# A feed-forward up product as seven block products, with activations and residual kept in DRAM

**Profiler page.** The page is one execution under the profiler, slowest core; times in us unless marked ns, Lnnn a source line. Parts: engine busy times, 40 slices in busy tenths (PEclk is TensorE's granted clock), DMA queues, the critical chain, the costliest instruction groups (busy, mean ns, idle before and its releaser), DMA issues. The chain is left out here.

```text
span 1677.9 us, 26605 instructions
## 1 busy us (share of the span) xinstructions
PE 1626.8 (97%) x9742; PEld 1504.6 (90%) x9742; DVE 1150.2 (69%) x1657; ACT 609.4 (36%) x1541; POOL 104.4 (6%) x80
## 2 busy tenths in 40 slices
PE   7999999998999999999999999999999999999998
PEld 6988887887987999999989999999999999999996
DVE  5579799798797234455567676676766667676677
ACT  5546546446445244211144231312313123131224
POOL 0000000000000223333320000000000000000000
PEclk9999999999999999999999999999999999999999
DMA  6320310401322522633222110211102012020102
GB/s 192 86 76 20 96 58 20 128 26 38 105 78 84 173 88 92 229 104 103 80 62 74 40 51 26 63 38 50 50 25 63 25 50 63 25 63 15 60 13 109
DMA packets 145799, 119.16 MB, mean 71 GB/s; under 512 B 6747, under 2 KB 130111, under 8 KB 145720
## 3 DMA queue, kind: packets, MB, share of 16 engines
q1 hardware_dynamic: 145720, 118.09, 22.7%
HBM read 95.57 MB, written 22.50 MB: 70 GB/s over the span
## 5 line engine op out<-in xcount | busy, mean ns | idle before, releaser
L1696 PE MATMUL bank<-h2hi,whi 128*128 128x368 f32 (+1 forms) x1056 | 346.2, 328 | 2.3 <-PEq L1702 2.3
L1696 PE MATMUL bank<-h2hi,wlo 128*128 128x368 f32 (+1 forms) x1056 | 346.0, 328 | 0.0
L1696 PE MATMUL bank<-h2lo,whi 128*128 128x368 f32 (+1 forms) x1056 | 345.4, 327 | 0.0
L1473 DVE TENSOR_TENSOR x<-bank,x 128x512 f32<-128x512 f32 x240 | 160.5, 688 | 148.3 <-PE bank L1463 143.3
L1463 PE MATMUL bank<-whi,mlh 128*128 128x512 f32 x608 | 218.1, 390 | 2.2 <-PEq L1483 1.2
L1696 PEld LDWEIGHTS bank<-h2hi,whi 128*128 128x128 f32 x1056 | 198.7, 188 | 2.8 <-issue 2.4
L1696 PEld LDWEIGHTS bank<-h2lo,whi 128*128 128x128 f32 x1056 | 198.8, 188 | 0.4
L1696 PEld LDWEIGHTS bank<-h2hi,wlo 128*128 128x128 f32 x1056 | 198.7, 188 | 0.0
L837 DVE SCALAR_TENSOR_TENSOR c_sb<-u,dww,c_sb 128x1118 f32<-128x1118 f32 x120 | 165.8, 1382 | 2.6
L1463 PEld LDWEIGHTS bank<-whi,mlh 128*128 128x128 f32 x608 | 114.2, 188 | 26.1 <-issue 3.0
L1463 PE MATMUL bank<-w5hi,mlh 128*128 128x512 f32 x352 | 136.9, 389 | 0.0
(11 more groups left out here) (223 smaller groups left out, 3238.4 us busy)
## 6 DMA issues: line engine op xcount, KB each, us to landing
wraw<-in_w_up SPq DMA_DIRECT2D x88, 256.0 KB, 3.2
wraw<-in_w_in SPq DMA_DIRECT2D x30, 512.0 KB, 4.9
wraw<-in_w_down SPq DMA_DIRECT2D x44, 256.0 KB, 2.8
scr_gate<-gst SPq DMA_DIRECT2D x11, 544.0 KB, 4.5
gch<-scr_gate SPq DMA_DIRECT2D x16, 368.0 KB, 3.9
xt<-in_x_prompt SPq DMA_DIRECT2D x8, 512.0 KB, 5.1
kpast<-in_cache_sb_k SPq DMA_DIRECT2D x16, 256.0 KB, 5.4
wraw<-in_w_out SPq DMA_DIRECT2D x16, 256.0 KB, 2.8
```

Source lines behind the costliest of these rows:

```text
L1473: dve.tensor_tensor(y, bank[banks[d % len(banks)]][:, :], y, ALU.add).then_inc(down_ev, 1)
L1696: mm = pe.matmul(bank[(3 * tau + c) % 4][:, 0:c1_ - c0], w[:, ws], x[:, k, c0:c1_], start=(k == 0 and n == 0), stop=(k == KT - 1 and n == 2))
```

**Timings so far.**

- time, median of 3: 1674.48 us (1673.59 to 1676.36)
- the profiled execution's own time: 1679.71 us
- its span: 1677.9 us
- TensorE busy: 1626.8 us, 97% of the span
- VectorE busy: 1150.2 us, 69%
- ScalarE busy: 609.4 us, 36%
- GpSimd busy: 104.4 us, 6%
- mean granted TensorE clock: 0.994 of full speed
- DMA, mean: 71 GB/s

**Computes.**

```python
x = x + (sigmoid(g_attn) * a + sigmoid(g_conv) * c) @ w_out          # here x is "x1"
up, new_ffn = causal_dwconv(rmsnorm(x, norm2_g) @ w_up, ffn_buf, ffn_dw_w, ffn_dw_b)   # D -> 2F, width 3
gate, val = jnp.split(up, 2, axis=-1)
x = x + (silu(gate) * val) @ w_down                                  # F -> D
y = rmsnorm(x, final_g)
```

**Patch.** Each pair of a gate tile and a value tile of w_up (128 columns each) and the 1024 features are taken as a 2x2 block matrix, and the 1024 prompt tokens with the features as another: tokens of tiles 0 to 3 and 4 to 7 are the two column halves. The product is made by seven block products (Winograd's form of Strassen's scheme) of 512 features x 512 columns in place of eight; GpSimd makes four sums of weight blocks for each pair and four sums of activation blocks once; partial sums are copied from PSUM by ScalarE (`snapshot`) and added by VectorE (`c11`, `c22`, `c12`). The 64 sample tokens are multiplied in plain FP32 from the raw weights (`sample_product`). The gated activations of each pair go to DRAM (`scr["g"]`), x1 goes there too (`scr["x1"]`) and comes back. After all 22 pairs the down product runs as three passes of three token tiles over 22 row blocks of w_down, accumulating in PSUM over all 22; w_down is loaded and split three times, and x1 is added once per tile. Loops are unrolled. The h2 stage takes the token tiles in the order 0, 4, 1, 5, ... and makes seven transposed combinations for each pair of token tiles.

```diff
+        def weight_sums(pool, i, raw):
+
+            if i == 0:
+                pool.wait_ge(raw4[0][0], 32 * (2 * NI - 1))
+                pool.wait_ge(raw4[0][1], 32 * (2 * NI - 1))
+            else:
+                pool.wait_ge(raw5_in[i % 2], 64 * (i // 2 + i % 2))
+                pool.wait_ge(lo_w, 5 * i)
+            a11, a12, a21, a22 = raw[:, 0, 0:512], raw[:, 0, 512:D], raw[:, 1, 0:512], raw[:, 1, 512:D]
+            s2, s1, s3, s4 = (stemp[:, x, :] for x in range(4))
+            pool.tensor_tensor(s1, a21, a22, ALU.add).then_inc(s_done, 1)
+            pool.tensor_tensor(s3, a11, a21, ALU.subtract).then_inc(s_done, 1)
+            pool.wait_ge(s_done, 4 * i + 1)
+            pool.tensor_tensor(s2, s1, a11, ALU.subtract).then_inc(s_done, 1)
+            pool.wait_ge(s_done, 4 * i + 3)
+            pool.tensor_tensor(s4, a12, s2, ALU.subtract).then_inc(s_done, 1)
+
+        HI_OPS = [(0, 2, lambda raw: raw[:, 0, :]),
+                  (2, 2, lambda raw: stemp[:, 0:2, :].rearrange("p x n -> p (x n)")),
+                  (4, 1, lambda raw: stemp[:, 2, :]),
+                  (5, 1, lambda raw: raw[:, 1, 512:D]),
+                  (6, 1, lambda raw: stemp[:, 3, :])]
...
+            def _(pool):
+                def lo_pair0(n):
+                    u, wide, src = HI_OPS[n]
+                    pool.wait_ge(hi_w, n + 1)
+                    pool.tensor_tensor(unit(wlo, u, wide), src(wraw), unit(whi, u, wide).bitcast(F32), ALU.subtract).then_inc(lo_w, 1)
+
+                def combos(j):
+                    a_, b_ = xn[:, (2 * j) % 4, :], xn[:, (2 * j + 1) % 4, :]
+                    pool.wait_ge(s5["xn5_done"], 2 * j + 2)
+                    if j:
+                        pool.wait_ge(s5["xt5_ready"], 7 * (j - 1) + 6)
+                    pool.tensor_tensor(tt[:, 0, :], b_[:, 0:512], a_[:, 0:512], ALU.subtract).then_inc(s5["t_done"], 1)
+                    pool.wait_ge(s5["t_done"], 4 * j + 1)
+                    pool.tensor_tensor(b_[:, 0:512], b_[:, 512:D], b_[:, 0:512], ALU.subtract).then_inc(s5["t_done"], 1)
+                    pool.tensor_tensor(tt[:, 1, :], b_[:, 512:D], tt[:, 0, :], ALU.subtract).then_inc(s5["t_done"], 1)
+                    pool.wait_ge(s5["t_done"], 4 * j + 3)
+                    pool.wait_ge(s5["xt5_ready"], 7 * j + 2)
+                    pool.tensor_tensor(a_[:, 512:D], a_[:, 512:D], tt[:, 1, :], ALU.subtract).then_inc(s5["t_done"], 1)
+
+                lo_pair0(0)
+                lo_pair0(1)
+                combos(0)
+                lo_pair0(2)
+                combos(1)
+                lo_pair0(3)
+                combos(2)
+                combos(3)
+                lo_pair0(4)
...
+                def hi_unit(j, m):
+                    n = 7 * j + m
+                    act.wait_ge(s5["xt5_ready"], n + 1)
+                    if UNITS5[m] == "T3":
+                        act.wait_ge(x1_out[j], 32)
+                    act.activation(combo_tile(UNITS5[m], 0, j), bank[n % 6][:, :], ACT.Copy).then_inc(s5["h2_hi"], 1)
...
+                def lo_unit(j, m):
+                    n = 7 * j + m
+                    dve.wait_ge(s5["h2_hi"], n + 1)
+                    dve.tensor_tensor(combo_tile(UNITS5[m], 1, j), bank[n % 6][:, :],
+                                      combo_tile(UNITS5[m], 0, j).bitcast(F32), ALU.subtract).then_inc(s5["h2_lo"], 1)
...
+                dve.wait_ge(s5["gain_in"], 16)
+                norm(0)
+                norm(1)
+                for j in range(4):
+                    add(4 * j + 4)
+                    add(4 * j + 5)
+                    lo_unit(j, 0)
+                    lo_unit(j, 1)
+                    add(4 * j + 6)
+                    lo_unit(j, 2)
+                    add(4 * j + 7)
+                    lo_unit(j, 3)
+                    norm(2 * j + 2)
+                    lo_unit(j, 4)
+                    lo_unit(j, 5)
+                    if j < 3:
+                        norm(2 * j + 3)
+                    lo_unit(j, 6)
...
+                down(4)
+                down(5)
+                for j in range(4):
+                    down(4 * j + 6)
+                    turn(j, 0)
+                    turn(j, 1)
+                    down(4 * j + 7)
+                    turn(j, 2)
+                    turn(j, 3)
+                    turn(j, 4)
+                    down(4 * j + 8)
+                    turn(j, 5)
+                    turn(j, 6)
+                    down(4 * j + 9)
+                pe.wait_ge(s5["xn5_done"], NT)
+                pe.wait_ge(s5["h2_lo"], 23)
...
+            PRODUCTS = [("P1", 0, "B11", 0, 1), ("P2", 1, "B21", 1, 1), ("P6", 2, "T2", 0, 2), ("P5", 3, "T1", 2, 2),
+                        ("P7", 4, "T3", 0, 3), None, ("P4", 5, "T4", 0, 4), ("P3", 6, "B22", 2, 5)]
...
+                def load_step(n):
+                    q, k = step_of(n)
+                    if n < 2:
+                        sp.wait_ge(lo_w, 5 * (NF - 2) + 4)
+                        sp.wait_ge(pr_done, 8 * (NF - 2) + 6)
+                    else:
+                        sp.wait_ge(lo5, 2 * n - 2)
+                    rows_ = w_down[:, k, :]
+                    for h in range(2):
+                        sp.dma_start(wraw[:, n % 2, 512 * h:512 * h + 512], rows_[:, 512 * h:512 * h + 512]).then_inc(step_in[n % 2], 16)
+                    sp.wait_ge(g_out, 32 * (k + 1) if q == 0 else 32 * NF)
+                    sp.dma_start(graw[:, n % 2, 0:gcols(q)], scr["g"][k, :, 384 * q:384 * q + gcols(q)]).then_inc(step_in[n % 2], 16)
+
+                def load_back():
+                    sp.wait_ge(pr_done, 8 * NF)
+                    sp.dma_start(fgain[:, :], a["final_g"].rearrange("(a n) -> a n", a=1).to_broadcast([P, D])).then_inc(back_in, 16)
+                    for h in range(2):
+                        sp.dma_start(x1[:, 4 * h:4 * h + 4, :], scr["x1"][4 * h:4 * h + 4].rearrange("t p n -> p t n")).then_inc(back_in, 16)
+                    sp.dma_start(x1s[0:DEC, :], scr["x1"][NT - 1, 0:DEC, :]).then_inc(back_in, 16)
...
+                def snapshot(i, x):
+                    act.wait_ge(pr_done, 8 * i + (1, 3, 5)[x])
+                    if i:
+                        act.wait_ge(cadd, 3 * (i - 1) + (1, 3, 2)[x])
+                    act.activation(snap[x][:, :], bank[4 * (i % 2)][:, :], ACT.Copy).then_inc(snap_ev, 1)
...
+                def step_hi(n):
+                    q, _ = step_of(n)
+                    act.wait_ge(step_in[n % 2], 48 * (n // 2 + 1))
+                    if n >= 5:
+                        act.wait_ge(dk_done, n - 4)
+                    elif n:
+                        act.wait_ge(pr_done, 8 * (NF - 1) + (0, 2, 4, 7, 8)[n])
+                    act.activation(whi[:, w_of5[n % 5], :], wraw[:, n % 2, :], ACT.Copy).then_inc(hi5, 1)
+                    if n >= 3:
+                        act.wait_ge(dk_done, n - 2)
+                    act.activation(gk[:, n % 3, 0:gcols(q)], graw[:, n % 2, 0:gcols(q)], ACT.Copy).then_inc(hi5, 1)
...
+                def c11(i):
+                    dve.wait_ge(pr_done, 8 * i + 2)
+                    dve.wait_ge(snap_ev, 3 * i + 1)
+                    if i:
+                        dve.wait_ge(cv_done, 2 * i - 1)
+                    dve.tensor_tensor(up[:, 0, 2:HALF + 2], bank[4 * (i % 2) + 1][:, :], snap[0][:, :], ALU.add).then_inc(cadd, 1)
+
+                def c22(i):
+                    dve.wait_ge(pr_done, 8 * i + 4)
+                    dve.wait_ge(snap_ev, 3 * i + 3)
+                    if i:
+                        dve.wait_ge(cv_done, 2 * i)
+                        dve.wait_ge(up_tail, 2 * i)
+                    dve.tensor_tensor(up[:, 1, HALF + 2:SEQ + 2], bank[4 * (i % 2) + 2][:, :], snap[2][:, :], ALU.add).then_inc(cadd, 1)
+
+                def c12(i):
+                    dve.wait_ge(pr_done, 8 * i + 8)
+                    dve.wait_ge(snap_ev, 3 * i + 2)
+                    if i:
+                        dve.wait_ge(up_tail, 2 * i)
+                    dve.tensor_tensor(up[:, 0, HALF + 2:SEQ + 2], bank[4 * (i % 2) + 2][:, :], snap[1][:, :], ALU.add).then_inc(cadd, 1)
+
+                def conv(i, x):
+                    tile, n, dst = NF * x + i, UPC - 2, (cvg, cvv)[x][:, 0:UPC - 2]
+                    if x == 0:
+                        dve.wait_ge(cadd, 3 * i + 3)
+                        if i:
+                            dve.wait_ge(g_done, i)
+                    else:
+                        dve.wait_ge(c21_ev, i + 1)
+                        if i:
+                            dve.wait_ge(g_out, 32 * i)
+                    dve.wait_ge(up_state, i + 1)
+                    dve.wait_ge(smp_ev, i + 1)
...
+                for i in range(NF):
+                    if i:
+                        c12(i - 1)
+                        conv(i - 1, 0)
+                        weights_lo(i, 3)
+                        weights_lo(i, 4)
+                    c11(i)
+                    if i:
+                        conv(i - 1, 1)
```

(221 more changed lines are left out.)

701 lines of the change are left out of this document (340 added, 361 removed).

**Estimate beforehand.** TensorE was taken to bound the feed-forward part: 61 us saved in the up product, less 36 us (h2 stage about 18, reload about 10, clock and bank waits perhaps 8), gives 25 us gained: 1649 us, range 1628 to 1688.

**Effect.** The kernel now needs 2.5% more time.

The changed kernel took 1716.77 us (median of 4, 1714.97 to 1721.0) against 1675.42 us (median of 4) for the kernel before: a ratio of 1.0251, 95% interval 1.0229 to 1.0274. That is outside the predicted range.

A forecast was written before the change was run, and what follows sets the result against it.

The forecast's parts named there:

- 21 us are saved, not 61: Up product: some 523 us of matmuls become 22 pairs of 21 us, 462 us, so 61 us less.
- 19.35 us a pair, not 19.0: Up product: each of 22 pairs needs 7 x 12 matmuls of 512 columns, 19.0 us.
- some 10 us, not 18: Between up and down: reload about 10 us of idle TensorE, clock and bank waits perhaps 8 us more.
- 16 short FP32 matmuls take about 2 us.: Sample group in each pair: 16 short FP32 matmuls take about 2 us, from FP32 transposes at 8.5 us for 64.
- The h2 stage ends about 18 us later.: Stage before the up product: all of h2 must finish first, with VectorE's evictions, additions, norms and GpSimd; about 18 us later.
- VectorE needs 16 to 18 us a pair and stays under TensorE.: Up product: VectorE's additions, passes, products and weight rest take some 16 to 18 us a pair, just under TensorE.
- The reload makes about 10 us of idle TensorE.: Between up and down: the 4.4 MB reload stands ahead of the next weights, about 10 us of idle TensorE.
- The down product keeps its 259 us.: Down product: it keeps its 1144 matmuls, 259 us; its additions into x1 weren't limiting.
- The strongest other side: Down product: 7 us loads make each of 66 steps 5 us, time near 1720 us; slower overall had 0.20.

**Why the prediction was wrong.**

The forecast was 25 us faster; the kernel became 41 us slower. **The main cause is the sample group's product in plain FP32.** Its 16 matmuls of 64 columns in each pair take 3.48 us of TensorE, 76.6 us in all. The old up product, sample columns included, was 3168 matmuls of 0.16 to 0.17 us, 523 us; the seven block products are 1848 of 0.229 us, 423 us, and the 76.6 us come on top. So the up product takes 502 us (22 pairs of 22.83 us): 21 us are saved, not 61. With 14 of the 16 left out the kernel took 1669.77 us, 47 us less and 0.3% under the kernel before; no other piece alone turned the sign. (That kernel prices the piece; it isn't a complete one, for it leaves out work that the kernel before does.) Their pace is the load of their weights, which an FP32 matmul makes twice: half the moved columns left it at 0.22 us a matmul, half the weight columns brought it to 0.125 us and the time to 1685.49 us.

Between the gain of 25 us and the loss of 41 us lie 66 us. Worked out from the traces, 33 of them are this price; 21 are the stage that makes h2 (39 us longer, with 8 us of up products that no longer run inside it, where 18 were forecast); 8 are the pace of the block products (19.35 us a pair, not 19.0) and 8 that of the down product; against that the reload of x1 and what follows it cost some 10 us, not 18. That makes 62; the rest stays open.

- *16 short FP32 matmuls take about 2 us.* This step failed worst. The price was read from FP32 transposes, 8.5 us for 64, 0.133 us each. But a transpose leaves one record in the trace, a plain FP32 matmul two, each with a weight load. Measured for the 16: 3.48 us, 33 us more over 22 pairs. The right row was there: in the attention of the kernel before, 4 plain FP32 matmuls with 128-column weights took 0.89 us, 0.22 us each. The Trainium skill, "TensorE: Matmul & The Clock Gate", section "LDWEIGHTS (loading the stationary operand)", has a load take, in ns, the columns of the stationary operand divided by 1.2; an estimate by it is 107 ns for 128 columns and 53 ns for 64. The trace agrees at 128, a load every 0.109 us; at 64 a load came every 0.0625 us, 17% above it.
- *The h2 stage ends about 18 us later.* It took 77 us in place of 46. The operations had been sized about rightly (VectorE was busy 44 us in the stage); the failed step is that their work was added up without the order in which the engines wait for each other. They form a ring: VectorE adds the two banks that TensorE waits for only after two norms and the last evictions, then waits itself for TensorE's next transposes; TensorE stood three times for 5.4 us, and the granted clock fell to 0.79 on average. With the two additions moved ahead, and nothing else, a turn fell from 17 to 11.5 us and the time by 10 us.
- *VectorE needs 16 to 18 us a pair and stays under TensorE.* It was busy 19.1 us a pair, more than forecast, but nothing waited for it while TensorE was busy for 22.8 us a pair. With 14 of the 16 short matmuls left out a pair stopped at 20.7 us: TensorE then waited for VectorE twice a pair, 0.6 us in all, where it had not waited before. The excess is the neighbour: passes that run beside GpSimd's weight sums took 2.23 us in place of 1.35, a weight rest 2.30 in place of 1.22, in all 3.5 us a pair; for the last two pairs, when GpSimd had no more sums to make, the same passes took 1.35 us. The Trainium skill, "SBUF — State Buffer", section "SBUF: two separate sides", says that a VectorE operation with two SBUF inputs and a GpSimd operation that reads SBUF contend for one shared port pair, which the one that starts first holds for its whole instruction while the other blocks. The trace agrees as far as it shows: a norm with two SBUF inputs, 1.28 us by itself, that began 0.7 us after a GpSimd subtraction took 3.18 us and ended 1.1 us after it.
- *The reload makes about 10 us of idle TensorE.* Right: 8.9 us of wait, and spreading the reload took 11.5 us off.
- *The down product keeps its 259 us.* Its matmuls came every 0.233 us rather than 0.226, 8 us more in 1144. The DMA traffic, 192 GB/s there against 47 in the loop of before, isn't needed for that pace: in the up product the 24 matmuls of a pair that read `ops_b` (the activation sums T1 and T2) also came every 0.233 us, in a stretch with no DMA traffic and GpSimd idle (1407.27 to 1412.90 us), and the 36 that read the plain blocks every 0.227 us at 124 GB/s. Whether it is where the operands lie was not tried.
- *The strongest other side* had a time close to the result, 1720 us, by a mechanism that didn't occur, so that its closeness is luck: loads that can't keep up with the down steps. TensorE was busy 40.00 of 40 us in the windows of the down product behind the reload, at a load time of 3.1 us.

With the short matmuls (nearly) left out, the additions early and the reload spread, the kernel took 1656.72 us, 20 us under the kernel before. That doesn't show yet that the seven products pay: this kernel leaves out 14 of 16 parts of the sample group's product, which cost the kernel before some 27 us of TensorE (an estimate: 14/16 of the 31 us that 64 of its 1088 columns took). What the runs show is that the pieces around the seven products cost more than these gave; a cheaper way to multiply the sample group was not tried.

**What to carry to other kernels.**

When an algorithm removes matmuls, price every small product that it leaves over by its weight loads, not by its columns: a plain FP32 matmul loads its weights twice, so that one of 64 columns cost here nearly what a rounded one of 512 does (0.2175 us against 0.229). Take such a price from rows of the same kind of matmul, and count its records. Sum the busy time of a stage only if its order allows overlap; an engine that frees another's last buffer should do so before its own long work. Work given to GpSimd isn't free for VectorE: check the same VectorE operation with and without GpSimd beside it.

**What the runs showed that was not expected.**

Cutting work made the kernel slower: with 32 in place of 64 columns in the short matmuls they took the same 3.49 us, but in 15 of 21 pairs the granted clock fell behind them, to 0.53 over 3.4 us in one of them, and the time rose from 1716.77 to 1746.77 us in a single run (26.7 us of it behind the unchanged part of the program). TensorE had been busy without a gap before the clock fell, 3.50 of 3.50 us. With 64 columns, or with 64 weight columns, it stayed at 1.00. Why it fell in these pairs and not in the other six stays open.
